# Products for the norms' factors placed between the tiles of an attention output product

**Trace summary.** The page is one execution under the profiler, slowest core; times in us unless marked ns, Lnnn a source line. Parts: engine busy times, 40 slices in busy tenths (PEclk is TensorE's granted clock), DMA queues, the critical chain, the costliest instruction groups (busy, mean ns, idle before and its releaser), DMA issues.

```text
span 738.2 us, 5942 instructions; the slowest of 8 cores (727.4 to 738.2 us)
## 1 busy us (share of the span) xinstructions
PE 477.9 (65%) x2350; PEld 212.6 (29%) x2350; DVE 344.7 (47%) x560; ACT 96.4 (13%) x228; POOL 95.3 (13%) x119
## 2 busy tenths in 40 slices
PE   0519449988966675566357547845688776675665
PEld 0417337766522232122025101201134121221111
DVE  0764468365553361933416701200993644435444
ACT  2101010101200000003021101100123222222112
POOL 1000000000000000000000000000016643434300
PEclk9858859998988888889568785586758886858667
DMA  8999999999999999999999999699989999999992
GB/s 259 334 340 337 345 335 345 343 337 340 345 344 339 347 342 342 336 346 347 348 341 343 314 317 344 239 332 343 348 298 327 339 348 336 323 343 345 321 347 122
DMA packets 25673, 242.10 MB, mean 328 GB/s; under 512 B 5495, under 2 KB 6263, under 8 KB 6391
## 3 DMA queue, kind: packets, MB, share of 16 engines
q0 software_dynamic: 16560, 144.07, 57.0%
q1 hardware_dynamic: 8496, 97.22, 38.9%
q10 hardware_dynamic: 590, 0.45, 0.2%
HBM read 260.59 MB, written 0.26 MB: 353 GB/s over the span
## 4 chain that ended last, share of the span: by engine, by line
DMA 69%; PE 17%; DVE 10%; ACT 2%; issue 1%; POOL 0%; DVEq 0%; POOLq 0%; ACTq 0%
DMA ring<-w_ada 19%; DMA wring<-w_p 17%; DMA v_rows<-v_experts,idx_v 13%; DMA wring<-w_out 6%; DMA wring<-w_uk 5%; DMA u_rows<-u_experts,idx 5%; DMA wring<-w_pq 4%; PE ps L623 2%; DVE acc L974 2%; PE ps L462 2%; PE ps L449 2%; DVE u_rows L1235 2%; PE ps L631 1%; PE ps L444 1%; PE ps L688 1%
## 5 line engine op out<-in xcount | busy, mean ns | idle before, releaser
L974 DVE SCALAR_TENSOR_TENSOR acc<-ring,small,acc 128x1024 f32<-128x1024 f32 (+1 forms) x105 | 182.8, 1741 | 94.5 <-DMA ring<-w_ada 91.5
L462 PE MATMUL ps<-wring,hT 128*128 128x512 f32 x128 | 77.2, 759 | 49.1 <-DMA wring<-w_p 48.3
L1235 DVE SCALAR_TENSOR_TENSOR u_rows<-u_rows,ps 128x1024 f32<-128x1024 f32 x64 | 75.5, 1219 | 58.9 <-PE ps L733 33.0
L784 PE MATMUL ps<-v_rows,mixw 128*32 128x512 f32 x256 | 45.8, 798 | 39.1 <-DMA v_rows<-v_experts,idx_v 39.1
L364 POOL DMA_DIRECT2D ring<-w_ada x40 | 21.3, 535 | 338.9 <-DVE acc L974 338.0
L449 PE MATMUL ps<-hT,wring 128*128 128x256 f32 x256 | 60.0, 387 | 0.0
L462 PEld LDWEIGHTS ps<-wring,hT 128*128 128x128 f32 x128 | 30.0, 247 | 96.0 <-DMA wring<-w_p 59.5
L449 PEld LDWEIGHTS ps<-hT,wring 128*128 128x128 f32 x256 | 47.7, 191 | 12.7 <-issue 6.8
L733 PE MATMUL ps<-hbw,sel 96*128 96x512 bf16 x128 | 46.5, 492 | 2.3 <-DVE u_rows L1235 1.9
L444 PE MATMUL ps<-hT,wring 128*128 128x256 f32 x128 | 37.3, 443 | 14.6 <-ACT hT L818 14.6
L370 POOL DMA_INDIRECT u_rows<-u_experts,idx x32 | 31.7, 989 | 48.7 <-DVE u_rows L1235 33.6
(11 more groups left out here) (258 smaller groups left out, 453.1 us busy)
## 6 DMA issues: line engine op xcount, KB each, us to landing
ring<-w_ada POOLq DMA_DIRECT2D x40, 2048.0 KB, 33.3
wring<-w_p SPq DMA_DIRECT2D x16, 1408.0 KB, 33.4
wring<-w_out SPq DMA_DIRECT2D x8, 2048.0 KB, 22.2
wring<-w_pq SPq DMA_DIRECT2D x8, 2048.0 KB, 21.0
wring<-w_gate SPq DMA_DIRECT2D x7, 2048.0 KB, 19.4
wring<-w_p SPq DMA_DIRECT2D x8, 1600.0 KB, 28.2
wring<-w_uq SPq DMA_DIRECT2D x3, 1536.0 KB, 34.9
hT<-x_all SPq DMA_DIRECT2D x1, 2048.0 KB, 14.2
```

Source lines behind the costliest of these rows:

```text
L462: mm(ps[:, n, :], hT[:, k, t * P:(t + 1) * P], w_tile(m)[:, c * 512:(c + 1) * 512], start=k == 0, stop=k == KD - 1)
L784: last = mm(ps[block_rows(j), 0, :], mix, v_rows[:, v_row(n), j * CB:(j + 1) * CB], start=n == 0, stop=n == len(UNITS) - 1)
L974: ins = stt(a, src, cs[:, k:k + 1], a, ALU.mult, ALU.add)
L1235: stt(half, half, 1.0, flat(ps[:, 1 + 2 * hf:3 + 2 * hf, :]), ALU.mult, ALU.mult, accum_out=dots[:, i, hf:hf + 1]).then_inc(u_dot, 1)
```

**Old kernel.**

| what | value |
|---|---|
| time, median of 3 runs | 742.24 us (739.75 to 744.69) |
| the profiled execution | 740.01 us |
| its span on the slowest core, core 5 | 738.2 us |
| spans of the cores | 727.4 to 738.2 us |
| busy: PE, DVE, ACT, POOL | 65%, 47%, 13%, 13% |
| chain of work that ended last | DMA 69%, PE 17%, DVE 10%, ACT 2% |
| mean transfer rate of core 5 | 328 GB/s |

**Computes.**

```python
mod = (cs @ w_ada[l] + b_ada[l]).reshape(B, 6, 1, D_MODEL)
shift1, scale1, gate1 = mod[:, 0], mod[:, 1], mod[:, 2]
shift2, scale2, gate2 = mod[:, 3], mod[:, 4], mod[:, 5]
...
x = x + gate1 * rmsnorm(o @ w_out[l], g_post_mix[l])
h2 = rmsnorm(x, g_pre_ffn[l]) * (1.0 + scale2) + shift2
y2 = peer(h2, w_peer_q[l], ...)      # begins with q = h2 @ w_q
```

**Change tried.** Four things move. (1) TensorE waits for `o_ok` at once, and the products for gate 1 go behind step 5 of the output product, the three `repeated` ones behind step 7, shift 2 behind step 9, scale 2 behind step 11. (2) ScalarE copies the three repeated factors ahead of the squares of the output product, not behind them. (3) VectorE forms `(1 + scale2) * g_pre_ffn` ahead of the norm of the output product. (4) `x1` is multiplied by that factor before the second norm's root is there, so that behind the root one operation is left in place of three.

```diff
--- before.py
+++ after.py
@@ -612,7 +612,7 @@
             pe.wait_ge(o_nrm, 1)
             feature_major(3, stage, ot_mm)
 
-            def own_product(name, bank, chunk):
+            def own_product(name, bank, chunk, between=lambda k: None):
 
                 for k in range(KD):
                     m = FIRST[name] + k // 2
@@ -624,6 +624,7 @@
                                   start=k == 0, stop=k == KD - 1)
                     if k % 2:
                         last.then_inc(w_used, 1)
+                    between(k)
 
             def repeated(bank, r, start=True, stop=True):
 
@@ -639,20 +640,27 @@
                     mm(ps[block_rows(j), bank, :], ones[:, 0:OWN], acc[:, g % 2, j * CB:(j + 1) * CB], start=True, stop=False)
                 repeated(bank, r, start=False).then_inc(mod_mm, 1)
 
-            pe.wait_ge(ld_wide, 16)
-            repeated(0, R_GATE1, stop=False)
-            pe.wait_ge(gate1_ev, 1)
-            for j in range(HS):
-                last = mm(ps[block_rows(j), 0, :], ident[:, j * OWN:(j + 1) * OWN], gg2[:, :], start=False, stop=True)
-            last.then_inc(gate1_mm, 1)
             pe.wait_ge(o_ok, 1)
-            own_product("out", 4, lambda k: oT[:, k, :])
-            for bank, r in ((5, R_OM), (6, R_PF), (3, R_OF)):
-                repeated(bank, r).then_inc(wide_mm, 1)
+
+            def for_the_norms(k):
+
+                if k == 5:
+                    pe.wait_ge(ld_wide, 16)
+                    repeated(0, R_GATE1, stop=False)
+                    for j in range(HS):
+                        last = mm(ps[block_rows(j), 0, :], ident[:, j * OWN:(j + 1) * OWN], gg2[:, :], start=False, stop=True)
+                    last.then_inc(gate1_mm, 1)
+                if k == 7:
+                    for bank, r in ((5, R_OM), (6, R_PF), (3, R_OF)):
+                        repeated(bank, r).then_inc(wide_mm, 1)
+                if k == 9:
+                    mod_wide(G_SHIFT2, 1, R_SHIFT2)
+                if k == 11:
+                    mod_wide(G_SCALE2, 2, R_SCALE2)
+
+            own_product("out", 4, lambda k: oT[:, k, :], for_the_norms)
             token_sum(S_Y, P, y_ss, y_sq, y_mm)
-            mod_wide(G_SHIFT2, 1, R_SHIFT2)
             token_sum(S_N, P, n_ss, n_sq, n_mm)
-            mod_wide(G_SCALE2, 2, R_SCALE2)
 
             pe.wait_ge(wide_ev, 3)
             pe.wait_ge(h2_ok, 1)
@@ -880,11 +888,11 @@
             act.wait_ge(o_aff, 1)
             fn(o_r, o_r, ACT.Sqrt).then_inc(o_root, 1)
 
-            act.wait_ge(w_used, END["out"])
-            fn(stage[:, :], ps[:, 4, :], ACT.Square, accum_out=y_ss).then_inc(y_sq, 1)
             for n, (dst, bank) in enumerate(((om, 5), (pf, 6), (gg2, 3))):
                 act.wait_ge(wide_mm, n + 1)
                 fn(dst[:, :], ps[:, bank, :], ACT.Copy).then_inc(wide_ev, 1)
+            act.wait_ge(w_used, END["out"])
+            fn(stage[:, :], ps[:, 4, :], ACT.Square, accum_out=y_ss).then_inc(y_sq, 1)
             act.wait_ge(y_aff, 1)
             fn(y_r, y_r, ACT.Sqrt).then_inc(y_root, 1)
             act.wait_ge(x1_ok, 1)
@@ -1089,18 +1097,21 @@
 
             dve.wait_ge(gate1_mm, 1)
             dve.wait_ge(wide_ev, 1)
-            link(tt(om[:, :], ps[:, 0, :], om[:, :], ALU.mult))
+            tt(om[:, :], ps[:, 0, :], om[:, :], ALU.mult)
+            dve.wait_ge(mod_mm, 1 + G_SCALE2)
+            dve.wait_ge(wide_ev, 2)
+            link(stt(sc2[:, :], ps[:, 2, :], 1.0, pf[:, :], ALU.add, ALU.mult))
+            dve.wait_ge(y_sq, 1)
             tt(t1[:, :], ps[:, 4, :], om[:, :], ALU.mult)
             rms_inverse(y_r, S_Y, D, y_mm, y_aff, y_root)
             dve.wait_ge(own_ev, 1)
-            stt(x1[:, :], t1[:, :], y_r, x1[:, :], ALU.mult, ALU.add).then_inc(x1_ok, 1)
+            ins = stt(x1[:, :], t1[:, :], y_r, x1[:, :], ALU.mult, ALU.add)
+            ins.then_inc(x1_ok, 1)
+            dve.wait_ge(x1_ok, 1)
+            tt(sc2[:, :], x1[:, :], sc2[:, :], ALU.mult)
 
             rms_inverse(n_r, S_N, D, n_mm, n_aff, n_root)
-            dve.wait_ge(mod_mm, 1 + G_SCALE2)
-            dve.wait_ge(wide_ev, 2)
-            link(stt(sc2[:, :], ps[:, 2, :], 1.0, pf[:, :], ALU.add, ALU.mult))
-            link(stt(h2[:, :], x1[:, :], n_r, sc2[:, :], ALU.mult, ALU.mult))
-            tt(h2[:, :], h2[:, :], ps[:, 1, :], ALU.add).then_inc(h2_ok, 1)
+            stt(h2[:, :], sc2[:, :], n_r, ps[:, 1, :], ALU.mult, ALU.add).then_inc(h2_ok, 1)
 
             dve.wait_ge(hb_part, 1)
             tt(rest[:, :], h2[:, :], hb[:, 0, :], ALU.subtract).then_inc(hb_rest, 1)
```

**Outcome.** The edit saved 0.54% of the run time.

The changed kernel takes 736.76 us (median of 20 runs, 733.75 to 744.53); the kernel before, on the same chip, 740.53 us (median of 20 runs, the three of the table above among them). The ratio is 0.9946, 95% interval 0.9928 to 0.9964: faster by 0.5%, about 4 us. In the profiled executions the cores' spans fell from 733.8 us (mean of eight, 727.4 to 738.2) to 730.6 us (725.2 to 735.0).

The account below looks back on a forecast made before the run. It took TensorE to bound the stage between the two products, but only DMA idle time as winnable: holes of 5.5 and 2.0 us, 7.5 us at most, counted as 5.5 us, giving 736.5 us, range 731.5 to 741.5.

Parts of the forecast that it names:

- h2 about 10 us earlier: Between output and query product: 5.3 us of repeated products plus about as much modulation and VectorE work, less norms laid bare.
- that is not what the end gains: At the kernel's end: the gain is less than h2's 10 us, as the query product closes on a tile transfer.
- the 22.8 us: Output product: a wait of TensorE for tiles of w_out on the chain, 22.8 us, where moved products could run.
- Only the time in which they stood idle can be won: Around the query product: DMA engines otherwise work at full share, so only their idle holes, 7.5 us at most, count.
- the sum of two holes: DMA idle time on core 5, 5.5 us plus 2.0 us: 7.5 us at most, counted as 5.5 us for the slowest core.
- first hole: DMA idle, 25% of 417 to 425 us, output product beginning late behind gate 1's products: 2.0 us to win.
- second hole: DMA idle, 69% of 472 to 480 us, ring full and nothing used while h2 is missing: 5.5 us to win.
- A core that streams shares the memory with its neighbours.: Cores streaming through the holes: with mostly smaller holes on other cores, lowers 7.5 us at most to 5.5 us.
- The inserted products delay the use of w_out tiles.: Rival, output product: 5.3 us behind step 7 makes the last w_out tile some 3 us later; ends near 744 us.

**Why the prediction was right, and which term was too large.**

**The main cause.** The kernel became 0.5% faster (ratio 0.9946, interval 0.9928 to 0.9964; medians 740.53 and 736.76 us) because `h2`, the input of the query product, is ready before the ring of weight tiles has nothing left to fetch. In the kernel before, TensorE made the factors of the norms behind the output product; all four slots of the ring were taken by the first tiles of `w_pq`, none was used, nothing more could be ordered, and the DMA engines stood still for 3.2 us as a mean of the cores (share 0.31 over 8 us on the slowest). The next tile was ordered only 0.8 us before the slowest engine had finished the last one, and was complete 8.6 us after it; in the changed kernel it was ordered 10.1 us before, and followed after 6.2 us. With the products placed between the tiles, `h2` comes 9.5 us earlier, that hole is gone, the last tile of `w_pq` is complete at 499.3 us in place of 503.7, the first gather starts at 540.2 us in place of 544.3, and about 4 us arrive at the end. With the kernel before changed only so that the output product starts early, and `h2` as late as ever, the time stayed (0.9996); with `h2` early and the late start kept, the gain was there (0.9921).

**"h2 about 10 us earlier", "that is not what the end gains".** Both right: 9.5 us earlier, 4 us gained. One reading on the way is off: the 22.8 us that the prediction calls TensorE's wait for tiles of `w_out` are the last tile's time from order to landing. TensorE stood idle ahead of that product's matmuls for 15.8 us in all on the same core, which was still room enough. Between the query product and the first gather lies routing that only computes, and it took the same time (35.4 us from the copy of that product's transposed result to the first gather before, 35.5 us changed, means of the cores), so the gain passed through.

**"Only the time in which they stood idle can be won" and the sum of two holes, 5.5 us for the slowest core.** The prediction added a hole of 2.0 us in 417 to 425 us, where the output product begins late, and one of 5.5 us in 472 to 480 us, where `h2` is missing, and took 2 us off. The direction is right, but that 736.5 us forecast and 736.76 measured lie so close is luck. The forecast started from 742.24 us, the median of three runs, where 20 runs give 740.53 us, and the gain of 3.8 us is smaller than the 5.7 us forecast: the two errors cancel. The term that was mis-sized is the first hole, 2.0 us, which is worth nothing that the times could show. With the products for gate 1 alone put back ahead of the output product, the hole came back (2.5 us of mean idle) and the kernel took 741.14 us where the one before took 746.26, ratio 0.9921 (0.9894 to 0.9948). With only those products moved in the kernel before, the hole closed and the time stayed, 0.9996 (0.9972 to 1.0020). The reason is in the arrivals of a tile's 16 parts, each read as one DMA engine's share. They lie 12 us apart for the third tile of `w_out`. In the first hole the fast engines stand still, all four slots being ordered or in use, but when the next tile is ordered the slowest engine still has 3.4 us left to fetch, and never stops. When the hole is filled the fast engines run ahead, the first part of the last `w_out` tile comes 4.8 us earlier, the last part 0.4 us, and TensorE waits for the last. Mean idle share is an average over 16 engines, and what a tile waits for is the slowest of them. The second hole shows the same from the other side: with the modulation products and the algebra put back behind the output product, 3.2 us of mean idle time stood there again, but the next tile was ordered 4.6 us before the slowest engine was through, followed after 6.4 us, and the kernel took 742.52 us against 746.26, ratio 0.9966 (0.9937 to 0.9995). The excess came out as a new hole ahead of the gathers: idle time in 530 to 560 us rose from 0.5 to 2.6 us, since the fast engines had finished the last weights some 7 us ahead of the slow ones, at 537.8 us, 2.4 us before the first gather; in the kernel before they finished them at 546.6 us, after it.

**"A core that streams shares the memory with its neighbours."** I took 2 us off the sum for this and for the smaller holes of other cores. The second part is seen (the second hole is 3.2 us in the mean, 5.6 us on core 5), and with the worthless first hole it accounts for a gain of this size. Contention was not isolated. One row speaks for it: in 472 to 480 us of the kernel before, while core 5's DMA engines had a share of 0.31, core 4's moved 397 GB/s, and 364 GB/s in the changed kernel, where both cores streamed at full share.

**"The inserted products delay the use of w_out tiles."** This rival did not happen. The `repeated` matmuls, 5.3 us on core 5 before, took 3.5 us as a mean of the cores where they now stand (4.2 us before; 2.8 us at the full granted clock, 5.3 us at half of it, in either place), and on every core TensorE still waited 2.3 to 4.1 us for the last tile of `w_out`.

**The algebra ahead of the root.** It shortens the way to `h2` by 1.3 us, and no gain of it is seen: with it undone alone the kernel took 742.33 us against 746.26 us, ratio 0.9948 (0.9925 to 0.9971), and the DMA engines hardly stopped (0.2 us idle). The interval is too wide to show that the 1.3 us are worth nothing.

**What stays open.** Why the arrivals of a tile's parts drift apart at all ahead of this stage, and which engines are slow, these traces don't tell. The second hole's 3.2 us of mean idle time gave 4.4 us at the last tile; in the kernel before, the three tiles behind the hole also took 20.5 us against 18.7 us, and I have no cause for that. Nor is it known why the kernel with the products for gate 1 kept in front was faster, at 0.9921, than the changed kernel at 0.9946; the intervals overlap, and the two were not run side by side.

**What to carry to other kernels.**

Where a ring of loads feeds TensorE, work that depends on nothing in flight belongs between the tiles, in the time TensorE waits for them; here it paid up to the point where the consumer freed a slot some 3 us before the slowest DMA engine had nothing left to fetch, and no gain was seen beyond. Before an idle share of the DMA engines is put down as a gain, ask which engines stood still. If all did because no slot was free and the consumer was late, it counts; if only those did that had run ahead of the others, filling it makes them run further ahead. The time of the next order against the first and the last part of the tile before it tells the two apart.

**What the runs showed of the hardware.**

The 16 parts of one 2 MB load landed 12 us apart in the third tile of `w_out` (mean of the cores), twice the 6.2 us that one tile takes after another in the changed kernel. A pause in which only the fast engines stop levels them: in the kernel before, whose output product begins late, the last `w_out` tile's spread is 2.9 us, and 7.3 us in the changed kernel, where it stays near 7 us up to the last tile of `w_pq` (7.2 us). The Trainium skill says that nothing orders DMAs across the 16 engines (DMA: Bandwidth & Descriptors, "Two DMAs through the same engine are not ordered"); these traces agree: in the changed kernel the last part of the fourth `w_pq` tile landed at 474.4 us and the first part of the fifth, ordered behind it, at 473.8 us (means of the cores).

The three `repeated` factors, the same 24 matmuls, took 2.78 us at a granted clock of 1.00 and 5.34 us at 0.50, in the kernel before (cores 6 and 0) and in the changed one (cores 6 and 3).
